# The squared decay of a gated recurrence by Square instead of a second Exp, and gelu two banks at a time

### What is the reference?

```python
r = sigmoid(einsum(xf, w_a) + b_a)
i = sigmoid(einsum(xf, w_x) + b_x)
log_a = -LRU_C * r * softplus(-lam)
a = exp(log_a)
u = sqrt(-expm1(2.0 * log_a)) * (i * xf)      # sqrt(1 - a*a)
_, h = associative_scan(combine, (a, u), axis=1, reverse=reverse)
...
y_lru = gelu(lru_g) * h_sum
```

### What does the change do?

`a` is computed first, by one Exp, and its square by Square of `a`, into the same tile as before; the column `COEF1` falls away. In the first pair of a chunk the two Squares stand behind both Exp and ahead of gelu; in the second pair each Square stands just ahead of the Sqrt of its tile. Gelu reads two banks (1024 positions) in an instruction, so it waits for the second `g` product of each half, and the next `u` products wait for a half to be read instead of a bank.

```diff
-            def gelu(s, c, t):
-                e.wait_ge(*FG.at(s, c, t))
-                e.activation(out=yTl[:, c, t * 512:(t + 1) * 512], in_=bank(t), func=AF.Gelu_apprx_tanh).then_inc(*GG.tick(s, c, t))
+            def gelu(s, c, hf):
+                e.wait_ge(*FG.at(s, c, 2 * hf + 1))
+                i = e.activation(out=yTl[:, c, hf * HT:(hf + 1) * HT].rearrange("p (a b) -> p a b", a=2), in_=PS[:, 2 * hf:2 * hf + 2, :], func=AF.Gelu_apprx_tanh)
+                i.then_inc(*GG.tick(s, c, hf))
...
                 e.wait_ge(*TAN.at(s, c, p, it, 0))
-                e.activation(out=q[:, :], in_=r[:, :], func=AF.Exp, bias=COEF1[:, col:col + 1], scale=COEF1[:, col:col + 1]).then_inc(*AEX.tick(s, c, p, it, 0))
-                e.activation(out=r[:, :], in_=r[:, :], func=AF.Exp, bias=COEFH[:, col:col + 1], scale=COEFH[:, col:col + 1]).then_inc(*AEX.tick(s, c, p, it, 1))
-
-            def lru_sqrt(s, c, p):
-                for it in range(2):
-                    q = a2_of(s, c, p, it)
-                    e.wait_ge(*AEX.at(s, c, p, it, 1))
-                    e.activation(out=q[:, :], in_=q[:, :], func=AF.Sqrt, bias=QTR, scale=-0.25).then_inc(*ASR.tick(s, c, p, it))
+                e.activation(out=r[:, :], in_=r[:, :], func=AF.Exp, bias=COEFH[:, col:col + 1], scale=COEFH[:, col:col + 1]).then_inc(*AEX.tick(s, c, p, it))
+
+            def lru_square(s, c, p, it):
+                e.wait_ge(*AEX.at(s, c, p, it))
+                e.activation(out=a2_of(s, c, p, it)[:, :], in_=ra_of(s, c, p, it)[:, :], func=AF.Square).then_inc(*ASQ.tick(s, c, p, it))
+
+            def lru_sqrt(s, c, p, it):
+                q = a2_of(s, c, p, it)
+                e.wait_ge(*ASQ.at(s, c, p, it))
+                e.activation(out=q[:, :], in_=q[:, :], func=AF.Sqrt, bias=QTR, scale=-0.25).then_inc(*ASR.tick(s, c, p, it))
...
                         lru_exp(s, c, 0, 1)
-                    for t in range(4):
-                        gelu(s, c, t)
-                    lru_sqrt(s, c, 0)
+                        lru_square(s, c, 0, 0)
+                        lru_square(s, c, 0, 1)
+                    for hf in range(2):
+                        gelu(s, c, hf)
+                    lru_sqrt(s, c, 0, 0)
+                    lru_sqrt(s, c, 0, 1)
...
                     lru_exp(s, c, 1, 1)
-                    lru_sqrt(s, c, 1)
+                    lru_square(s, c, 1, 0)
+                    lru_sqrt(s, c, 1, 0)
+                    lru_square(s, c, 1, 1)
+                    lru_sqrt(s, c, 1, 1)
```

More of the change, by code:

```diff
@@ L189, in emit_program @@
     COEFH = SMALL[:, 0:8]
-    COEF1 = SMALL[:, 8:16]
     GBAH = SMALL[:, 16:24]
@@ L277, in emit_program @@
     AEX = sig("a_exp")
+    ASQ = sig("a_square")
     ASR = sig("a_sqrt")
@@ L619, in u_mm @@
                 if c > 0:
-                    e.wait_ge(*GG.at(s, c - 1, t))
+                    e.wait_ge(*GG.at(s, c - 1, t // 2))
                 else:
@@ L667, in q_mm @@
                 if blk == 0:
-                    e.wait_ge(*GG.at(s, 3, 3))
+                    e.wait_ge(*GG.at(s, 3, 1))
                     e.wait_ge(*WUQ.at(s))
@@ L1129, in lru_exp @@
                 col = d * 4 + c
-                r, q = ra_of(s, c, p, it), a2_of(s, c, p, it)
+                r = ra_of(s, c, p, it)
                 if early(s, c, p) and it == 0:
@@ L1236, in token_slot @@
                     lru_exp(s, 0, 0, 1)
+                    lru_square(s, 0, 0, 0)
+                    lru_square(s, 0, 0, 1)
             def y_square(s, blk):
@@ L1425, in lru_out @@
                 e.wait_ge(*HSUM.at(s, c))
-                e.wait_ge(*GG.at(s, c, 3))
+                e.wait_ge(*GG.at(s, c, 1))
                 i = e.scalar_tensor_tensor(out=yTl[:, c, :], in0=h[0][:, :], scalar=CST[:, C_GGRP + c:C_GGRP + c + 1], in1=yTl[:, c, :], op0=ALU.mult, op1=ALU.mult)
@@ L1612, in setup @@
                 e.tensor_scalar(out=COEFH, in0=TMP8, scalar1=-4.0, scalar2=None, op0=ALU.mult)
-                e.tensor_scalar(out=COEF1, in0=TMP8, scalar1=-8.0, scalar2=None, op0=ALU.mult)
                 e.tensor_scalar(out=GBAH, in0=CST[:, C_GBA:C_GBA + 8], scalar1=0.5, scalar2=None, op0=ALU.mult)
```

### Where does the old version spend its time?

The page is one execution under the profiler, slowest core; times in us unless marked ns, Lnnn a source line. Parts: engine busy times, 40 slices in busy tenths (PEclk is TensorE's granted clock), DMA queues, the critical chain, the costliest instruction groups (busy, mean ns, idle before and its releaser), DMA issues.

```text
span 1891.2 us, 34094 instructions; the slowest of 8 cores (1883.3 to 1891.2 us)
## 1 busy us (share of the span) xinstructions
PE 1718.7 (91%) x11884; PEld 869.5 (46%) x11884; DVE 1267.9 (67%) x1493; ACT 1221.0 (65%) x1377; POOL 358.0 (19%) x634
## 2 busy tenths in 40 slices
PE   4676599999999999999997667999999999999998
PEld 2322255557644444444553224555674444444443
DVE  3869973445588989844546998444457988897322
ACT  4599999999744454423536999999995444543111
POOL 3600141221211111112340004212121111110000
PEclk9878799999999999999999788999999999999999
DMA  9300051444746455437452001434474454542332
GB/s 239 58 1 0 23 117 31 110 110 115 150 51 63 55 56 63 51 88 227 149 114 69 0 23 38 101 82 106 106 155 79 52 66 51 65 53 51 130 107 98
DMA packets 201205, 156.09 MB, mean 83 GB/s; under 512 B 163792, under 2 KB 170704, under 8 KB 201040
## 3 DMA queue, kind: packets, MB, share of 16 engines
q0 software_dynamic: 109728, 47.07, 21.4%
q1 hardware_dynamic: 91312, 106.84, 20.1%
HBM read 149.02 MB, written 33.55 MB: 97 GB/s over the span
## 4 chain that ended last, share of the span: by engine, by line
PE 55%; ACT 20%; DVE 10%; issue 10%; DMA 3%; POOL 1%; ACTq 0%; DVEq 0%; SPq 0%; POOLq 0%
PE ps L875 19%; PE ps L891 14%; ACT PT L1165 11%; PE ps L779 7%; DVE acc L1544 4%; DVE acc L1540 4%; PE ps L755 4%; PE ps L828 3%; PE ps L639 2%; PE ps L627 2%; PE ps L596 1%; PE ps L662 1%; ACT acc L1197 1%; DMA w_in_f<-w_in 1%; ACT ra L1119 1%
## 5 line engine op out<-in xcount | busy, mean ns | idle before, releaser
L875 PE MATMUL ps<-hnT,wupb 128*128 128x512 bf16 x2816 | 608.8, 379 | 0.0
L1165 ACT ACTIVATE PT<-ps 128x1024 bf16<-128x1024 f32 x512 | 496.2, 1022 | 16.9 <-PE ps L779 9.8
L875 PEld LDWEIGHTS ps<-hnT,wupb 128*128 128x128 bf16 x2816 | 275.3, 98 | 330.8
L1197 ACT ACTIVATE acc<-ps,CST 128x1024 f32<-128x1024 f32 x176 | 208.6, 1199 | 192.6 <-PE ps L875 191.8
L779 PE MATMUL ps<-QT,KT 96*128 96x512 bf16 (+1 forms) x1280 | 304.7, 335 | 15.4 <-ACT PT L1165 10.3
L1540 DVE SCALAR_TENSOR_TENSOR acc<-ps,CST,acc 128x1023 f32<-128x1023 f32 (+1 forms) x176 | 225.2, 1280 | 48.7 <-ACT acc L1197 44.1
L1544 DVE SCALAR_TENSOR_TENSOR acc<-ps,CST,acc 128x1023 f32<-128x1023 f32 (+1 forms) x176 | 225.8, 1283 | 18.7 <-DVE acc L1540 0.5
L828 PEld LDWEIGHTS ps<-VA,PT 128*128 128x128 bf16 x4096 | 191.8, 97 | 95.7 <-issue 2.4
L828 PE MATMUL ps<-VA,PT 128*128 128x65 bf16 x4096 | 207.3, 193 | 0.4 <-ACT PT L1165 0.4
L1242 ACT ACTIVATE ysq<-yo 128x1024 bf16<-128x1024 f32 x32 | 33.8, 1056 | 207.2 <-DVE yo L1564 207.2
L1934 POOL DMA_DIRECT2D wupb<-w_up x88 | 78.1, 894 | 461.3 <-PE ps L875 413.0
(11 more groups left out here) (188 smaller groups left out, 2055.6 us busy)
## 6 DMA issues: line engine op xcount, KB each, us to landing
wupb<-w_up POOLq DMA_DIRECT2D x88, 256.0 KB, 6.7
xt<-x SPq DMA_DIRECT2D x32, 512.0 KB, 7.3
h1t<-x SPq DMA_DIRECT2D x32, 512.0 KB, 4.6
out<-h1t SPq DMA_DIRECT2D x32, 512.0 KB, 2.7
hr<-out SPq DMA_DIRECT2D x32, 512.0 KB, 4.7
out<-yo SPq DMA_DIRECT2D x32, 512.0 KB, 3.0
wdbA<-w_down POOLq DMA_DIRECT2D x22, 256.0 KB, 7.6
wdbB<-w_down POOLq DMA_DIRECT2D x18, 256.0 KB, 7.6
```

The lines of the kernel that those rows point to most:

```text
L875: i = e.matmul(bank(part * 4 + t), wupb[j % 2][:, k, part * 128:(part + 1) * 128], hnT[:, t, k, :], start=k == 0, stop=k == 7)
L1165: e.activation(out=PT[g % 4][:, :].rearrange("p (a b) -> p a b", a=2), in_=PS[:, 2 * (g % 2):2 * (g % 2) + 2, :], func=AF.Exp).then_inc(*E ...
L1197: i = e.activation(out=acc[part][:, hf * HT:(hf + 1) * HT].rearrange("p (a b) -> p a b", a=2), in_=PS[:, part * 4 + hf * 2:part * 4 + hf * ...
```

### What were the times without the change?

| what | value |
|---|---|
| median of 3 runs | 1892.57 us (lowest 1891.61) |
| profiled execution | 1892.81 us, span 1891.2 us on its slowest core |
| spans of the 8 cores | 1883.3 to 1891.2 us |
| mean granted TensorE clock | 0.961 to 0.966 of full |
| PE busy | 1718.7 us (91%) |
| DVE (VectorE) busy | 1267.9 us (67%) |
| ACT (ScalarE) busy | 1221.0 us (65%) |

### What was predicted before the run?

ScalarE was taken to bound the recurrence: 8.4 us saved, less 1 to 1.5 us for turns, left about 7; with half counted in middle chunks, about 5 us came off, giving 1887.5 us, range 1884 to 1892.

### What happened to the run time?

About level: a run takes 0.23% more time than it did.

The changed kernel takes 1896.81 us against 1892.12 us of the kernel before (medians of 20 runs each): ratio 1.0023, 95% interval 1.0015 to 1.0031. It is slower by some 4 us, where 5 us less were forecast. In some runs of most kernels the cores of a die are granted a lower clock and take some per cent longer; ratios and means over cores leave these runs out, the medians hold them. The slowest core of eight sets this time; the mean of the eight cores' spans is 1890.3 us, and 1886.7 us for the kernel before in the series that ran beside the first experiments, so the loss is not that of one unlucky core.

The account below looks back on a forecast made before the run.

Parts of the forecast that it names:

- TensorE waits there: In the recurrence, some 135 us for each of two sequences, TensorE was taken to wait; no size given.
- ScalarE sets the pace: In the recurrence ScalarE, busy 34.3 of 35 us, was taken to set the pace; 8.4 us of its time saved.
- gelu's later start and the later release of its banks: In the recurrence, both were said to fall where TensorE waits anyway, so to cost nothing.
- Square in place of Exp: In the recurrence, 1056 ns or a little less against 1232: about 0.18 us for each of 32 tiles, 5.6 us.
- Gelu in pairs: In each chunk, two gelus of about 1022 ns for four of 600: 0.36 us saved, 2.8 us over eight chunks.
- The turn from Square to its own Sqrt: In a chunk's second pair each Sqrt waits for the Square directly before it: 0.1 us each, 1 to 1.5 us lost.
- The gain for the first pair of the second sequence: That pair lies beside the down projection and was said to give nothing.
- The rival that was named: Second pair: Square missing from Sqrt's table, two more 1283 ns loads a chunk, about 1905 us; no chance of its own.
- The bound by VectorE: In the middle chunks VectorE has about 1 us of slack in a period near 33.5 us; half the gain counted.

Follow-up runs that it names:

- the first experiments: Four kernels: changed kernel with Square back ahead of the read 1897.17 us, with gelu single 1893.47, with Squares grouped 1893.52; kernel before with one Exp moved 1897.69.

### Why was the prediction wrong?

**Main cause.** The change was forecast to save 5 us, from 1892.57 to 1887.5 us, and cost 4: 1896.81 us, ratio 1.0023 (1.0015 to 1.0031), outside the stated range of 1884 to 1892. The main cause is the order of ScalarE's work in the second pair of a chunk. Before, two Exps of a tile lay between ScalarE's two reads of the next chunk's recurrence input (the u product) and covered the time in which TensorE makes its second half. The change leaves one Exp there and does the Square behind the second read. ScalarE then waits about 1.0 us for TensorE in a chunk of the first sequence and 0.6 to 2.2 us in one of the second, where it waited at most 0.8 us before, and does the Square afterwards. With that order given to the kernel before, which has no Square and no paired gelu, the ratio was 1.0024 (1.0014 to 1.0034). With only the Square put back ahead of the read in the changed kernel, the mean span of the eight cores fell from 1890.3 to 1886.7 us, that of the kernel before. The median of the slowest core did not fall with it: it was 1897.17 us, ratio 1.0015 (1.0001 to 1.0028), as the cores of that kernel lie further apart. So it is shown that the order alone costs as much as the change lost, and that without it the average core loses nothing; that the order alone explains the time of the slowest core is not shown.

**The step that failed** was "TensorE waits there", with the sum built on it: ScalarE sets the pace, so each instruction made shorter there is time won. TensorE does wait in sum, but in two places of a chunk ScalarE waits for it, at the u read and at the second half of gelu. The timeline of the kernel before had the line, a wait of 0.3 to 0.6 us for the u product in several chunks of the first sequence, and the sum took no account of where an instruction stood, only of how long it was. The diff did show the moved Square; what the prediction counted of its place was the turn to Sqrt alone. From the same step the forecast put gelu's later start and the later release of its banks at nothing: with gelu in single banks again the mean span fell by 2.0 us, to 1888.3 us.

**Why the product is late.** TensorE starts it only behind gates that wait for ScalarE's own tanh, and it runs at the lower clock for part of it. TensorE had stood still for 2.9 us ahead of the first of these gates; over the last gates and the product the granted clock was 0.75 of full, between the two levels of 1.2 and 2.4 GHz, and the 16 matmuls took 4.58 us. With extra matmuls in TensorE's gaps it was 1.00 and they took 3.62 us. ScalarE's wait for it in the first sequence then fell from 3.2 to 0.2 us with the Square still behind the read, and the changed kernel fell from 1896.81 to 1890.92 us. So more than half of the order's price hangs on the clock: with the Square moved ahead of the read the mean span fell by 3.6 us without the extra matmuls, and by 1.5 us with them, each mean being good to about half a microsecond.

**The terms of the sum.**
- Square in place of Exp: forecast 0.18 us a tile, measured 0.19 (1043 against 1233 ns). Right. The Trainium skill, page "ScalarE: Activation LUTs", section "What ACT_TABLE_LOAD costs", puts each per-partition pointer operand at about 93 ns; Exp has two and Square none, and the trace agrees.
- Gelu in pairs: forecast 0.36 us a chunk, from four times 600 against two times 1022 ns. This term was mis-sized. Instructions of ScalarE that follow each other overlap: four gelus were 2.06 us from start to end, two pairs 1.94, so 0.12 us a chunk and 1 us in all, not 2.8. The same section of that page says that ACTIVATEs back to back overlap by about 93 ns, and the timeline comes near it with 110 ns (a gelu of 600 ns followed by the next after 490 ns).
- The turn from Square to its own Sqrt: forecast 0.1 us, measured 0.19 us where nothing stands between them. That Sqrt starts 1.13 us after its Square, where two independent Squares start 0.94 us apart. In the other tile of the pair a table load stands between the two. (Sixteen turns of 0.1 us would be 1.6 us; the forecast wrote 1 to 1.5.)
- The gain for the first pair of the second sequence, put at nothing, was 0.5 us: from the table load of that pair to that of its Sqrt it is 17.57 us instead of 18.07.

**The rival that was named**, Square missing from Sqrt's table, did not come: ScalarE has no table load between the two.

**The bound by VectorE**, for which the forecast halved the gain in the middle chunks, did not show. Take as a chunk's length the time from one table load for the first pair's Sqrt to the next. With the Square ahead of the read the short chunks are 32.99 us instead of 33.49, and ScalarE's busy time in them fell by about as much, from 32.8 to 32.2 us; with the extra matmuls some chunks took 32.50 us, so VectorE did not set 32.99. What held the gain back was TensorE: other chunks are about 34.1 to 34.5 us in every kernel without extra matmuls, the one before included. In them ScalarE waits for the u and the g product, 0.9 us in a chunk of the kernel before and 1.2 to 1.6 us in one of the kernel with the Square ahead: a faster ScalarE only waits longer. That is why even the mended order gave 1886.7 us of mean span, no less than the kernel before.

**What stays open.** With gelu in single banks again the kernel took 1893.47 us, and with the two Squares ahead of the two Sqrts 1893.52 us, both better than the order alone allows and, at a ratio of 1.0008, not to be told from the kernel before. Each takes back 1.7 to 2.0 us of the 3.6 us that the mean span had lost, and how these parts overlap with that of the order was not separated. The Square ahead of the read together with gelu in single banks was not run.

### What carries over to other kernels?

When an engine waits for another in a few places of a loop, ask of every instruction on which side of the wait it stands: work ahead of the wait is free up to the wait's length, and work behind it costs its full time. A shorter instruction in front of a wait gives nothing, and one that moves from in front of it to behind can cost more than it saves; here 1.04 us moved ate a saving of 0.19 us a tile. Count a series of short instructions by the distance of their starts, not by their durations, and where the engine waited for is granted the full clock only in part, read the wait from the chunk with the lowest granted clock.

### What did the hardware show beside that?

Chunks of one kernel, with the same instructions, took 32.99 or 34.29 us; in the short one the g product took 7.07 us, in the long one 8.80 us, and the granted clock over it was 1.00 and 0.80, though TensorE is not the busiest engine of the stage. Matmuls whose results nothing reads made the kernel before 1.6 us faster in mean span.

GpSimd and VectorE held each other up. In the changed kernel VectorE's product in the second pair of chunk 3 no longer waits for its Sqrt, as it did for 1.07 us before, and so meets GpSimd's small products. GpSimd, then VectorE, of the changed kernel, core 3:

```profile
223.01 0.45 POOL L1921 TENSOR_TENSOR qst<-qt,qt 128x128 bf16<-128x128 f32 x1
223.42 1.44 POOL L1920 TENSOR_TENSOR qst<-qt,qt 128x128 bf16<-128x128 f32 x1
224.82 2.50 POOL L1921 TENSOR_TENSOR qst<-qt,qt 128x128 bf16<-128x128 f32 x1
```

```profile
223.08 1.46 DVE L1415 TENSOR_TENSOR iu<-iu,a 128x1024 f32<-128x1024 f32 x1
224.72 2.35 DVE L1423 TENSOR_TENSOR_SCAN hl<-ra,hl,iu 128x1024 f32<-128x1024 f32 x1 [0.18 <-DVE iu L1415]
```

The small products took 1.44 and 2.50 us instead of 0.46, and VectorE's product 1.46 us instead of 1.23. The Trainium skill, page "GPSIMD Engine Reference", section "Specifications", names VectorE instructions with two SBUF inputs as the case in which the two contend; the product has two, and the trace agrees. On VectorE it costs 0.2 us for this product, and as much for the next (1.42 us), which does not explain the result.
